# The border units of the two later layers taken by halves of the tokens

## What was changed

At the four borders the last two units before the border are taken for the first half of the tokens, one after the other, and then for the second half. Square sums, root, reciprocal, residual and split go by halves too, so the first half's norm is worked on while PE has the second half's matmuls. The first two units behind the border go by halves likewise; their weights are split ahead of time, into spare buffers where a slot is still in use (`wx`: two pairs at `out` to `up0`, one at `down1` to `in`). The squares of the second norm move out of the border, to ACT and DVE in the next stage; POOL has no part in these borders any more. The filler matmuls there go. The output leaves in 16 transfers instead of 8. Counters and semaphores that follow from this are left out below.

```diff
+        spare = [((e - 8 * UNIT) // 256 * 256, (e - 4 * UNIT) // 256 * 256) for e in ((KD + FFH) * LB, (KD + 2 * FFH) * LB)]
+        spare.append(((KD + 2 * FFH) * LB, s0 + 3 * LB + (-s0 - 3 * LB) % 256))
+        wx = [(at(f"whx{j}", o, UNIT, F32R), at(f"wlx{j}", o1, UNIT, F32R)) for j, (o, o1) in enumerate(spare)]
+        w2 = [(whi[j], wlo[j]) for j in range(2)]
...
+            def half(self, t, k, h, stride=L):
+                c = k * stride + self.first * (stride == L) + h * self.n // 2
+                return t[:, c:c + self.n // 2]
+            def cols(self, t, h):
+                return t[:, h * self.n // 2:(h + 1) * self.n // 2]
...
+            def half_tile(stage, w, u, m, h, ks, hi, lo, span, stride, done=None):
+                for k in ks:
+                    mm = passes([bank(split_banks(stage, span, u) + 2 * m + h, span.n // 2)], w, m * stage.nk + k,
+                                [span.half(hi, k, h, stride)], [span.half(lo, k, h, stride)], k == 0, k == stage.nk - 1)
+                if done is not None:
+                    mm.then_inc(done, 1)
...
+            def sum_half(n, h, count, b, span):
+                after(pe, n["acc"], count)
+                nc.tensor.matmul(bank(b, span.n // 2), ones, span.cols(acc2, h), start=True, stop=True
+                                 ).then_inc(n["pe"].sem, 1)
+            def first_units(stage, w, n, span, amid):
+                for h in range(2):
+                    orders = [(k, (0, 1)) for k in range(KD)] if h == 0 and w[1] is not w2[stage.slot(1)] else [
+                        (k, (u,)) for u in range(2) for k in range(KD)]
+                    for step, (k, us) in enumerate(orders):
+                        after(pe, n["lo"], h * KD + k + 1)
+                        for u in us:
+                            if h == 0 and k == 0:
+                                pe.wait_ge(lo_ready, stage.u0 + u + 1)
+                            for m in range(2):
+                                half_tile(stage, w[u], u, m, h, [k], ahi, alo, span, L,
+                                          (unit_done if m else tile0_done) if h and k == KD - 1 else None)
+                        if h == 0 and step == amid[0]:
+                            amid[1]()
+            def unscaled_rest(n, stage, span, end=None):
+                slot = stage.slot(1)
+                def sums():
+                    pe.wait_ge(psum_free[slot], stage.used(0, 1) + 1)
+                    sum_squares(n, KD, (slot * 2 + 1) * span.parts, span)
+                amid = {2: sums}
+                if end is None:
+                    amid[3] = lambda: after(pe, n["std"], 1)
+                linear2(stage, ahi, alo, span, None, 0, None, amid, end, stride=L, first=span.first, begun=2)
...
                 stage = PLAN[f"in_{l}"]
-                unscaled(y["n_pre"], stage, end=3)
+                if l:
+                    down = PLAN[f"down1_{l - 1}"]
+                    first_units(stage, [wx[2], w2[stage.slot(1)]], y["n_pre"], every,
+                                (2, lambda: sum_half(layers[l - 1]["n_mpost"], 1, KD + 2, down.slot(0) * 4 + 3, every)))
+                    unscaled_rest(y["n_pre"], stage, every, 3)
+                    after(pe, y["n_pre"]["std"], 1)
+                else:
+                    unscaled(y["n_pre"], stage, end=3)
...
-                linear2(stage, ahi, alo, span, mixed, 4, stride=L, first=span.first)
+                linear2(stage, ahi, alo, span, mixed, 4, None, None, 2, stride=L, first=span.first)
+                for h in range(2):
+                    for u in (2, 3):
+                        slot = stage.slot(u % 2)
+                        if h == 0:
+                            claim(stage, 1, u % 2)
+                        for m in range(2):
+                            half_tile(stage, w2[slot], u, m, h, range(KD), ahi, alo, span, L,
+                                      (unit_done if m else tile0_done) if h else layer_sems["half_done"])
+                            if h and u == 2 and m == 0:
+                                sum_half(y["n_post"], 0, KD, split_banks(stage, span, 2), span)
                 up = PLAN[f"up0_{l}"]
-                free_banks(up)
-                spin(5)
-                sum_squares(y["n_post"], KD, 0, span)
-                spin(32)
-                unscaled(y["n_mpre"], up, span)
+                first_units(up, wx[0:2], y["n_mpre"], span,
+                            (2, lambda: sum_half(y["n_post"], 1, KD + 4, split_banks(stage, span, 2) + 1, span)))
+                unscaled_rest(y["n_mpre"], up, span)
                 for h in range(2):
                     if h:
                         linear2(PLAN[f"up{h}_{l}"], ahi, alo, span, stride=L, first=span.first)
                     f2lo_ok = y[f"f2lo_ok{h}"]
-                    linear2(PLAN[f"down{h}_{l}"], f2hi, f2lo, span, lambda k: after(pe, f2lo_ok, k + 1))
-                spin(8)
-                sum_squares(y["n_mpost"], KD, 0, span)
-                if l + 1 < LAYERS:
-                    spin(32)
+                    linear2(PLAN[f"down{h}_{l}"], f2hi, f2lo, span, lambda k: after(pe, f2lo_ok, k + 1),
+                            **({"end": KD - 2} if h else {}))
+                stage = PLAN[f"down1_{l}"]
+                sums_at = stage.slot(0) * 4 + 2 if span.parts == 2 else 1
+                for h in range(2):
+                    for u in (KD - 2, KD - 1):
+                        slot = stage.slot(u % 2)
+                        if h == 0:
+                            claim(stage, u // 2, u % 2)
+                        for ks in (range(FFH // 2), range(FFH // 2, FFH)):
+                            half_tile(stage, w2[slot], u, 0, h, ks, f2hi, f2lo, span, span.n,
+                                      (unit_done if h else layer_sems["half_done"]) if ks[0] else None)
+                            if h and u == KD - 2 and ks[0] == 0:
+                                sum_half(y["n_mpost"], 0, KD, sums_at, span)
+                if l + 1 == LAYERS:
+                    sum_half(y["n_mpost"], 1, KD + 2, sums_at + 2, span)
...
+            def split_spare(j, u):
+                act.wait_ge(raw_in[u % 2], 16 * (u // 2 + 1))
+                nc.scalar.activation(wx[j][0][:, :], raw[u % 2][:, :], ACT.Copy).then_inc(hi_ready, 1)
+            def split_unit(u, done):
+                act.wait_ge(unit_done, done)
+                act.wait_ge(raw_in[u % 2], 16 * (u // 2 + 1))
+                nc.scalar.activation(whi[u % 2][:, :], raw[u % 2][:, :], ACT.Copy).then_inc(hi_ready, 1)
+            def square_half(n, q, h, src, span):
+                after(act, n["acc"], q - 1)
+                nc.scalar.activation(span.cols(sq3[q % 2], h), src, ACT.Square).then_inc(n["sq"].sem, 1)
+            def root_half(n, nk, h, b, span):
+                after(act, n["pe"], h + 1)
+                nc.scalar.activation(span.cols(std, h), bank(b, span.n // 2), ACT.Sqrt, bias=col("eps6", 0),
+                                     scale=1.0 / (nk * P)).then_inc(n["std"].sem, 1)
+            def fold_half(post, n, g, k, h, span):
+                after(act, post["dve"], h * KD + k + 1)
+                nc.scalar.activation(span.half(ahi, k, h), span.half(hres, k, h), ACT.Copy, scale=col(g, k)
+                                     ).then_inc(n["hi"].sem, 1)
...
-                for u in range(stage.n - 1):
-                    split_next(stage, u // 2, u % 2)
-                    out_unit(u // 2, u % 2, stage.slot(u % 2))
-                u = stage.n - 1
-                act.wait_ge(unit_done, stage.u0 + u + 1)
-                out_unit(u // 2, u % 2, stage.slot(u % 2))
-                split_next(stage, u // 2, u % 2)
-                root(y["n_post"], KD, 0, span)
-                for k in range(KD):
-                    after(act, y["n_post"]["dve"], k + 1)
-                    fold(y["n_mpre"], f"mlp_pre_{l}", k, span)
+                def out_half(u, h, m):
+                    if h == 0:
+                        act.wait_ge(layer_sems["half_done"], 6 * l + 2 * (u - 2) + m + 1)
+                    elif m == 0:
+                        act.wait_ge(tile0_done, stage.z0 + u + 1)
+                    else:
+                        act.wait_ge(unit_done, stage.u0 + u + 1)
+                    src = bank(split_banks(stage, span, u) + 2 * m + h, span.n // 2)
+                    square_half(y["n_post"], 4 + 4 * h + 2 * (u - 2) + m, h, src, span)
+                    o = nc.scalar.activation(span.half(zres, 2 * u + m, h), src, ACT.Copy)
+                    if h and m:
+                        o.then_inc(psum_free[stage.slot(u % 2)], 1)
+                def folds(h, ks):
+                    for k in ks:
+                        fold_half(y["n_post"], y["n_mpre"], f"mlp_pre_{l}", k, h, span)
+                up = PLAN[f"up0_{l}"]
+                for u in range(2):
+                    split_next(stage, 0, u)
+                    out_unit(0, u, stage.slot(u))
```

(216 more changed lines are left out.)

21 lines of the change are left out of this document (11 added, 10 removed).

## The computation

```python
for l in range(DEPTH_2):
    a = rmsnorm(h, mix_pre_g[l])
    proj = a @ w_in[l]
    ...                                   # attention and a gated convolution give y
    h = h + rmsnorm(y @ w_out[l], mix_post_g[l])
    a = rmsnorm(h, mlp_pre_g[l])
    f = jnp.square(jax.nn.relu(a @ w_up[l])) @ w_down[l]
    h = h + rmsnorm(f, mlp_post_g[l])
return h[:, N_META:]

def rmsnorm(x, g):
    y = x * lax.rsqrt(jnp.mean(x * x, axis=-1, keepdims=True) + EPS)
    return y * g
```

## Where the time went without the edit

| | |
|---|---|
| time, median of 3 | 2431.4 us (2427.88 to 2432.72) |
| the profiled execution's own time | 2428.74 us |
| its span in the profile | 2427.0 us |
| PE busy | 2300.4 us (95%) |
| DVE busy | 1455.1 us (60%) |
| ACT busy | 1013.1 us (42%) |
| POOL busy | 130.5 us (5%) |
| chain that ended last | PE 71%, DVE 14%, DVE's queue 7%, ACT 3% |

### One profiled run, no edit

One profiled execution on the slowest core, in us unless ns is written; L12 is line 12 of the kernel. 1 busy time (PEld: TensorE's weight loads), 2 busy tenths in 40 slices (PEclk: granted clock), 3 DMA queues, 4 the chain that ended last, 5 costly groups with the idle time before them and its releaser, 6 DMA issues.

```text
span 2427.0 us, 35471 instructions
## 1 busy us (share of the span) xinstructions
PE 2300.4 (95%) x13208; PEld 2000.0 (82%) x13208; DVE 1455.1 (60%) x1687; ACT 1013.1 (42%) x1388; POOL 130.5 (5%) x77
## 2 busy tenths in 40 slices
PE   7998999898899999999999989999999999999996
PEld 6776777676787788888899989999998987788885
DVE  6757888879866565654666465225346655632544
ACT  5456666653352555532535433223222454422321
POOL 0000010123000000000200020000010002000000
PEclk9999999999999999999999999999999999999998
DMA  3222222211222122233211112222222101222221
GB/s 143 94 97 83 81 97 95 95 70 70 87 87 87 70 88 102 91 134 139 91 53 53 53 70 87 87 87 88 100 73 91 53 36 70 87 104 86 104 87 52
DMA packets 34499, 207.55 MB, mean 86 GB/s; under 512 B 4802, under 2 KB 4802, under 8 KB 10980
## 3 DMA queue, kind: packets, MB, share of 16 engines
q1 hardware_dynamic: 28128, 194.66, 22.2%
q10 hardware_dynamic: 6276, 11.57, 1.7%
HBM read 204.05 MB, written 2.17 MB: 85 GB/s over the span
## 4 chain that ended last, share of the span: by engine, by line
PE 71%; DVE 14%; DVEq 7%; ACT 3%; issue 3%; ACTq 1%; DMA 0%; SPq 0%
PE PS L481 22%; PE PS L483 22%; PE PS L485 22%; DVE vout L1603 3%; DVEq L1596 3%; DVE wlo L1409 2%; PE PS L818 1%; DVEq L1497 1%; ACT whi L920 1%; DVE hres L1498 1%; PE PS L844 1%; DVEq L1533 1%; DVE xbc L1529 1%; DVE zres L1496 1%; DVE rstd L1488 1%
## 5 line engine op out<-in xcount | busy, mean ns | idle before, releaser
L481 PE MATMUL PS<-ahi,whi 128*128 128x512 f32 (+1 forms) x2472 | 754.7, 345 | 27.9 <-DVE alo L1482 12.1
L483 PE MATMUL PS<-alo,whi 128*128 128x512 f32 (+1 forms) x2472 | 740.6, 340 | 0.0
L485 PE MATMUL PS<-ahi,wlo 128*128 128x512 f32 (+1 forms) x2472 | 739.6, 339 | 0.0
L1409 DVE TENSOR_TENSOR wlo<-raw,whi 128x2048 fp32r<-128x2048 f32 x176 | 402.9, 2289 | 506.1 <-ACT whi L920 506.1
L920 ACT ACTIVATE whi<-raw 128x2048 fp32r<-128x2048 f32 x179 | 342.9, 1915 | 716.9 <-PE PS L485 711.8
L481 PEld LDWEIGHTS PS<-ahi,whi 128*128 128x128 f32 x2472 | 426.2, 189 | 98.9 <-issue 33.1
L483 PEld LDWEIGHTS PS<-alo,whi 128*128 128x128 f32 x2472 | 426.1, 189 | 51.4 <-issue 1.9
L485 PEld LDWEIGHTS PS<-ahi,wlo 128*128 128x128 f32 x2472 | 425.5, 189 | 51.4
L483 PE MATMUL PS<-f2lo,whi 128*128 128x264 f32 (+1 forms) x768 | 204.2, 320 | 0.0
L485 PE MATMUL PS<-f2hi,wlo 128*128 128x264 f32 (+1 forms) x768 | 204.0, 320 | 0.0
L481 PE MATMUL PS<-f2hi,whi 128*128 128x264 f32 (+1 forms) x768 | 203.8, 319 | 0.0
(11 more groups left out here) (255 smaller groups left out, 2743.4 us busy)
## 6 DMA issues: line engine op xcount, KB each, us to landing
raw<-weights SPq DMA_DIRECT2D x181, 1024.0 KB, 4.8
acs_b<-acs_rows ACTq DMA_DIRECT2D x34, 256.0 KB, 3.3
const<-const ACTq DMA_DIRECT2D x2, 1232.0 KB, 5.2
x_in<-x_t SPq DMA_DIRECT2D x4, 512.0 KB, 5.1
out_t<-hres SPq DMA_DIRECT2D x8, 256.0 KB, 2.0
cols<-columns SPq DMA_DIRECT2D x1, 385.0 KB, 6.8
const<-const SPq DMA_DIRECT2D x1, 256.0 KB, 6.9
acs_rows<-dtt ACTq DMA_DIRECT2D x1, 64.0 KB
```

Of the source, the lines that this page charges most:

```text
L481: nc.tensor.matmul(o, wh, h, start=first, stop=False)
L483: nc.tensor.matmul(o, wh, h, start=False, stop=False)
L485: mm = nc.tensor.matmul(out[j], wl, hi[j], start=False, stop=last)
L1409: v.tensor_tensor(wlo[s][:, :], raw[s][:, :], whi[s][:, :].bitcast(F32), ALU.subtract).then_inc(lo_ready, 1)
```

## Forecast, written ahead of the run

PE was taken to bound the time between borders, DVE's chain at them. Of 73.8 us that can be won, 32 stay lost or are added, leaving 42, less 2 for waits: 2391 us predicted, between 2380 and 2405.

## Timing with the edit

The kernel now needs 1.6% less time.

The changed kernel takes 2391.24 us (2390.38 to 2394.54) against 2431.26 us before (2427.88 to 2432.72): a ratio of 0.9844, 95% interval 0.9832 to 0.9856. The gain is 40.0 us.

A forecast was written before the change was run, and what follows sets the result against it.

The forecast's parts named there:

- lost PE time: At the three inner borders, PE time lost behind DVE's chain: some 18.5, about 16.0 and 17.5 us.
- 21.8 us on the last: At the last border, which has no stage work: 21.8 us, counted among the 73.8 us that can be won.
- 3.5 us at each border to `up0`: At each border to the up stage, 3.5 us expected to stay lost after the change.
- 7 at the one to `in`: At the border to the in stage, 7 us stay lost; its second unit splits only once the slot is free.
- 15 at the end: At the end, 15 us stay lost: the last half's root, reciprocal, eight tiles and store remain behind PE.
- 3 for narrower matmuls: In layer 1, 3 us more for loading weights for narrower matmuls.
- 2 in reserve: Over the whole kernel, 2 us taken off the gain for waits between engines.
- An operation on half a tile: In DVE's norm at the borders, a half-width operation estimated at 0.4 us, against 0.68 at full width.
- the half reciprocal: In DVE's norm at the borders, estimated at 1.75 us, against 3.45 us for the full one.
- the 11.5 of the prediction: DVE's work per half at a border: about 11.5 us, nearly balanced with PE's 96 matmuls or 11.7 us.
- The strongest way to the other side: At borders, half-width operations cost DVE nearly full price, PE waits about 20 us each; near 2440 us; slower 0.04.
- 0.7 us as the price of a tile: In DVE's chain at the borders, a full-width operation was taken to need 0.68 us.

## Looking back

### Why the prediction was right, and where it was short

**What the gain is.** The main cause is that DVE's norm of the first half now runs beside PE's matmuls of the second half. With everything of the change kept except that the first half's square sum comes behind the second half's matmuls, so that this overlap is gone, the kernel took 2420.06 us, and 2419.11 us with filler matmuls in PE's wait, against 2391.24: some 28 of the 40 us. What stays without the overlap is some 10 us. The second cause is that DVE is rid of POOL, and it is of that size: with POOL put back beside DVE the changed kernel took 2401.22 us, 10 us more, and the kernel before with nothing but the second norm's squares and their additions moved out of three borders took 2416.96, 13.1 us less. As far as these gains can be added up, halves and spare buffers by themselves won nothing; they are what makes the overlap possible.

**Which engine bounds a border.** The prediction put about 52 us of lost PE time on three borders (33.4, 30.9 and 32.4 us long, with about 14.9 us of stage matmuls in each) and 21.8 us on the last, and called DVE's chain the bound. That held. DVE was busy 27.6 us with the residual's tiles and reciprocal in the first border before and 26.1 after; what changed is that half of this work lies beside stage matmuls of the two units before the border, and that PE waited only 2.2 us for the rest, in seven pieces of at most 0.3 us.

**What stays lost, border by border.** Forecast were 3.5 us at each border to `up0`, 7 at the one to `in`, 15 at the end, 3 for narrower matmuls and 2 in reserve: 34 in all. Measured between the same instructions in the two traces, the borders gave 14.2, 9.1, 12.6 and 3.0 us of 18.5, 16.0, 17.5 and 21.8, so 4.3, 6.9, 4.9 and 18.8 stay: 34.9. That the sum came out is in part luck: three of the four borders kept more than forecast, 6.0 us together, and the 5 us set aside for narrower matmuls and waits took it up.

**The term that was too small: the end.** 15 us were forecast behind PE's last matmul. The trace has 17.1, from DVE's last addition of PE's result to `zres`, which releases the rest, to the end of the span (start, duration, engine):

```profile
2368.90 0.42 DVE L1700 TENSOR_TENSOR hres<-hres,zres 128x256 f32<-128x256 f32 x1
2371.48 0.42 DVE L2322 TENSOR_TENSOR zres<-zres,PS 128x256 f32<-128x256 f32 x1 [2.16 <-PE PS L509]
2372.04 0.48 DVE L1698 SCALAR_TENSOR_TENSOR zres<-zres,cols,rstd 128x256 f32<-128x256 f32 x1
```

The fixed order puts that addition between the third and fourth tile of the first half. DVE stood idle for 2.16 us before it, with five tiles of the first half still to do, and did them behind PE's end, from 2372.04 to about 2377. Then come the reciprocal, 1.75 us, eight tiles of two operations in about 7.7 us, and the store to 2388.6. Besides, the last two units took 23.45 us by halves (2348.03 to 2371.48) where two whole ones take 21.76 at the 10.88 us spacing before them. These 1.7 us are what the runs show of the 3 us that were set down for narrower matmuls; the prediction had no row for that term. So 18.8 of 21.8 us stayed, and the end gave 3.0.

**The price of a half.** An operation on half a tile was estimated at 0.4 us and the half reciprocal at 1.75; the trace has 0.43 to 0.49 and 1.80 (1.75 with 256 columns). A half of the chain is therefore 13.1 us of DVE (26.1 for both) and not the 11.5 of the prediction, beside 11.7 us of PE. The strongest way to the other side, near 2440 us, needed half operations at nearly full price; they cost about 64% of a full one (488 of 764 ns, with POOL away in both).

**What the prediction did not name: POOL.** Slow tiles of 1.7 us stood in the chain of waits of the kernel before, six to a border, and the prediction took 0.7 us as the price of a tile and did not ask why. They were tiles held up by POOL's square additions: all 18 end 0.55 to 0.57 us after one of these does, and with the additions moved away the same tiles took 0.71 to 0.76 us in the mean. With POOL given about as many columns to work on beside the changed kernel's borders, one of the three operations on a half tile took 0.74 us in place of 0.49, 3.6 to 3.9 us more a border in the trace. The estimate of 0.4 us a half operation comes near only because the change also takes POOL away, and that a quarter of the gain came this way was no part of the prediction's reasoning.

**The border to the `in` stage.** It was forecast to win less for its second unit, whose weights have only the normal slot. It won 9.1 us against 14.2 and 12.6, and PE waits 1.25 us there for that unit's low part. Giving the borders to `up0` the same lack cost them 2.0 and 2.2 us; with the 1.5 to 2.5 us less that this border had to give, that leaves at most 0.6 us not accounted for.

### What to carry to other kernels

Where a chain on one engine must follow a complete reduction, and the matmul engine idles behind it, split the last units before the border by columns, so that the chain's first half has the second half's matmuls beside it; the halves cost the vector engine more instructions (here 61 to 64% of a full one each for the tiles), and it pays because they are hidden. Before sizing such a chain look for operations of one shape at two prices (0.76 and 1.83 us here), and ask what runs beside the slow ones. And place a wait for the last result behind the work that is already there, or the engine idles with work at hand, as for 2.16 us at the end here; no run here moved that wait.

### What the runs showed of the hardware

- A granted clock of 0.50 (1.2 GHz, the lower of its two levels) costs time at a border, too. With the first half's square sum put late, PE waited 6.0 us at the first border and then had 0.50 for some six microseconds of stage matmuls; the root of the second half, which needs PE's second square sum, began at 1416.63 us, and at 1414.60 with fillers that held 1.00. DVE's operations behind it lost 1.7 us by this, and 0.4 us at the second border. The medians of the two kernels are 2420.06 and 2419.11 us, so fillers won a microsecond where the overlap wins 28.
- The same work can meet either clock. In the attention of layer 1 PE was busy for 2.23 of 4.00 us and then kept 1.00 in the trace of the kernel before; in the trace of the kernel with only the squares moved it was busy for 2.20 of 4.00 us and then had 0.50, with 25 matmuls in 6.70 us in place of 53, which cost about 3.2 us. A stretch of one trace can be off by that much.
- In the changed kernel the granted clock is 1.00 through the three inner borders with no filler at all, where the kernel before had 0.95 in two of them with 37 turns of filler. PE's waits there are at most 0.7 us at the borders to `up0` and 1.25 us at the one to `in`.
- A DVE operation of 0.69 to 0.77 us on two tiles in SBUF took 1.63 to 1.84 us when a POOL addition on tiles of the same size had started first, and ended 0.55 to 0.57 us after POOL did, in 18 of 18 cases at three borders.
